# Moving one early condition unit behind the others, and adding its part of q and k as a bias

## The chip, the cores and the metric

One core of a Trainium2 chip runs the whole program. The metric is device time in microseconds of one execution. The engines are TensorE (PE; its weight loads are PEld), VectorE (DVE), ScalarE (ACT), GpSimd (POOL) and SyncE (SP), which issues most DMAs. All numbers are fp32.

## The reference, cut to what matters

```python
cond = jax.nn.silu(c)
mod = cond @ ada_w[l] + ada_b[l]
sh1, sc1, g1, sh2, sc2, g2 = jnp.split(mod[:, None, :], N_MOD, axis=-1)

xm = x * (1 + sc1) + sh1
proj = xm @ w_in[l]
q, k, v, z, gate_logits = jnp.split(proj, [...], axis=-1)
...
mix = jnp.sum(gates * branches, axis=2) @ w_out[l]
x = layer_norm(DEEPNORM_ALPHA * x + g1 * mix, ln1_g[l], ln1_b[l])
hm = x * (1 + sc2) + sh2
f = grouped_moe(hm, ...)
x = layer_norm(DEEPNORM_ALPHA * x + g2 * f, ln2_g[l], ln2_b[l])
```

x is 256 tokens by 2048 channels, c one vector of 2048. The weights of the condition, `ada_w`, are six parts (shift 1, scale 1, gain 1, and the same for the second sub-layer) of 2048 x 2048. `w_in` is 2048 x 9216; the experts, 16 of them, follow in the second sub-layer and take most of the time.

## The kernel before, in words

All weights pass once through a ring of three slots in SBUF, in units of 4 MiB (2048 rows x 512 columns, loaded as two halves of 2 MiB). SyncE issues the loads in the order of a list, `STREAM`; before it loads a unit it waits until the unit that had the slot is used (`unit_used`). The loads run one after the other on one queue, so the list is also the order in which they land.

A *condition unit* (`ada`) gives 512 numbers of the condition. `ADA_UNITS` names the units as (part, block j): block j is the j-th quarter of the 2048 channels, 0 to 3. Some units are multiplied on TensorE (`ada_multiply`, 16 products of a 128x32 weight with 512 columns, four of them side by side in the array, then a copy by ScalarE), others on VectorE (`ada_part`, 16 steps over 128x512; `ADA_EARLY_DVE` lists them). In both cases `ada_step` then sums over the partitions with four tiny products against a column of ones, and `ada_take` on VectorE adds the bias of the condition.

The first eight units are scale 1 and shift 1 of the four blocks. When both of a block are there, VectorE makes the four chunks of `xm` of that block, in place in `region_a` (`xmT`), with one fused multiply and add each. A *row block* (`rows`, r) holds 512 rows of `w_in` for q columns 0 to 511, 512 to 1023 and k columns 0 to 511 (`BY_ROWS` = 3 units, 3 MiB); TensorE multiplies it with the four chunks of xm of block r into six banks (six jobs, `row_step`), which add up over r = 0 to 3. ScalarE then copies the six banks to `qT` and `kT` (`evict`). Row blocks 1 and 3 don't lie in the ring but in `region_b` and `region_d`, the second after the first is used (`ODD_ROWS`).

```python
ADA_UNITS = [(m, j) for j in range(4) for m in (SC1, SH1)] + [(m, j) for m in (G1, SC2, SH2, G2) for j in range(4)]
ADA_EARLY_DVE = (3, 5, 7)
...
for _r in range(4):
    STREAM += [("ada", 2 * _r), ("ada", 2 * _r + 1), ("rows", _r)]
```

Behind row block 3 the other units of `w_in` come, here called w3 (z, first half), w4 (z, second half), w5 (v, first half) by their number in `W_UNITS`, and between them the condition units of the later parts, ada8, ada9 and so on. w3 to w6 and the gate units are multiplied with a Strassen scheme (`prod`): seven products M1 to M7 of half size, for which POOL combines quarters of the weight in the ring (`combine`), VectorE sums blocks of xm (`block_sums`, into `region_x`) and VectorE and ScalarE put the results together. M1 of w3 uses the bank of the first job, so it waits for its eviction.

Behind w4, SyncE also stores a small table of position biases from `region_f` to DRAM, spread out for 128 partitions (`store_bias_rows`, the *Toeplitz store*, L632). The next loads, ada9 and w5, are queued behind it; ada9 waits until all products of w3 are done.

## Time and profile before

| what | value |
|---|---|
| median of 3 runs | 1768.33 us (1766.83 to 1769.42) |
| the profiled execution | 1769.38 us, its span 1767.7 us |
| granted TensorE clock, mean | 0.933 |
| TensorE busy | 1510.8 us, 85% |
| VectorE, ScalarE, POOL busy | 584.6, 188.8, 362.5 us |
| moved by DMA | 629.55 MB, mean 356 GB/s |
| the chain that ended last | PE 63%, DMA 31% |

Times below count from the start of the span. The busy share is a mean over stages with different limits: the front (to about 150 us: condition, q and k), the rest of the first sub-layer (to about 760 us) and the experts. The change touches the front alone. A matmul in fp32 shows as two records in the trace, so 16 products read x32. In a timeline row, the bracket at the end is the time that the engine stood still before it and what released it.

### The profile page before, as it was taken

To read this page: it belongs to the slowest core of one execution; us is meant where nothing else is said; L and a number is where in the kernel's file an instruction comes from. 1 tells how busy PE (TensorE), PEld (TensorE's weight loads), DVE (VectorE), ACT (ScalarE), POOL (GpSimd) and SP (SyncE) were. 2 spreads that over 40 slices of the span, in tenths; PEclk is the share of its full clock that TensorE was granted. 3 is DMA by queue.
4 is the path that set the end of the run, shared out by engine and by line. 5 is a ranking of instruction groups with operands and counts; after the bars stand their busy time and mean duration, and the time that the engine had idled before them with its cause. 6 is when DMAs were issued, how large, how long until landed. Compare 5 with 4: busy or idle time off the path is not lost.

```text
span 1767.7 us, 27610 instructions
## 1 busy us (share of the span) xinstructions
PE 1510.8 (85%) x12032; PEld 1000.0 (57%) x12032; DVE 584.6 (33%) x1095; ACT 188.8 (11%) x456; POOL 362.5 (21%) x161
## 2 busy tenths in 40 slices
PE   7799999999999999986699955798976666898558
PEld 6588788888888878653444522433433324335223
DVE  0453557877576243431111211113011110212013
ACT  0001012200001100041100100100101001001002
POOL 0005630187677877300000000000000000000000
PEclk9899999999999999988899988898998778899889
DMA  9997896588778654549997899998999999999996
GB/s 386 424 425 218 347 386 263 236 335 353 315 313 351 285 208 179 233 164 427 428 410 280 333 425 427 425 427 356 386 426 426 425 428 426 419 416 414 427 425 266
DMA packets 50926, 629.55 MB, mean 356 GB/s; under 512 B 5763, under 2 KB 8228, under 8 KB 11840
## 3 DMA queue, kind: packets, MB, share of 16 engines
q1 hardware_dynamic: 49192, 621.32, 85.0%
q10 hardware_dynamic: 1560, 5.80, 0.8%
q8 instruction: 123, 2.02, 0.5%
q14 instruction: 51, 0.42, 0.1%
HBM read 623.43 MB, written 3.67 MB: 355 GB/s over the span
## 4 chain that ended last, share of the span: by engine, by line
PE 63%; DMA 31%; issue 2%; DVE 2%; POOL 1%; SPq 1%; ACT 0%; DVEq 0%; ACTq 0%; POOLq 0%
PE bank L1635 23%; PE bank L925 14%; DMA ring<-in_w_up_gate 10%; DMA ring<-in_w_down 9%; PE bank L1397 8%; PE bank L954 6%; DMA region_g<-in_w_up_gate 5%; PE bank L1473 4%; DMA region_g<-in_w_down 4%; DMA ring<-in_ada_w 2%; PE bank L888 2%; PE bank L966 2%; DMA ring<-in_w_in 1%; POOL ring L773 1%; PE bank L961 1%
## 5 line engine op out<-in xcount | busy, mean ns | idle before, releaser
L773 POOL TENSOR_TENSOR ring<-ring 128x1024 f32<-128x1024 f32 x152 | 360.0, 2396 | 329.4 <-DMA ring<-in_w_in 226.7
L925 PE MATMUL bank<-ring,region_b 128*32 128x256 f32 (+1 forms) x3104 | 305.5, 477 | 120.3 <-DMA ring<-in_w_up_gate 94.5
L925 PEld LDWEIGHTS bank<-ring,region_b 128*32 128x32 f32 (+1 forms) x3104 | 129.1, 129 | 278.9 <-issue 142.6
L954 PE MATMUL bank<-ring,region_f 128*32 128x256 f32 (+1 forms) x1920 | 171.0, 449 | 56.3 <-DMA ring<-in_w_down 56.2
L1635 PE MATMUL bank<-ring,region_a 128*128 128x256 f32 x768 | 171.4, 380 | 2.7 <-DVE region_e L2406 2.2
L1635 PE MATMUL bank<-ring,region_x 128*128 128x256 f32 x768 | 170.4, 379 | 0.9 <-issue 0.8
L1635 PEld LDWEIGHTS bank<-ring,region_a 128*128 128x128 f32 x768 | 145.3, 190 | 25.5 <-issue 5.2
L1635 PEld LDWEIGHTS bank<-ring,region_x 128*128 128x128 f32 x768 | 145.3, 190 | 21.1 <-issue 1.1
L954 PEld LDWEIGHTS bank<-ring,region_f 128*32 128x32 f32 (+1 forms) x1920 | 71.2, 122 | 140.8 <-issue 63.8
L2721 DVE TENSOR_TENSOR work<-work,bank 128x128 f32<-128x128 f32 (+1 forms) x32 | 10.3, 321 | 423.1 <-ACT work L1900 423.1
L2208 DVE SCALAR_TENSOR_TENSOR bank<-ring,condT,bank 128x512 f32<-128x512 f32 x192 | 144.8, 754 | 5.8
L1397 PE MATMUL bank<-region_a,ring 128*128 128x256 f32 x384 | 84.9, 379 | 0.0
L1397 PEld LDWEIGHTS bank<-region_a,ring 128*128 128x128 f32 x384 | 72.3, 190 | 10.3 <-issue 1.0
L2658 DVE TENSOR_TENSOR region_a<-bank,region_a 128x512 f32<-128x512 f32 x88 | 54.6, 683 | 67.9 <-PE bank L966 67.9
L2208 DVE SCALAR_TENSOR_TENSOR ada_rows<-ring,condT,ada_rows 128x512 f32<-128x512 f32 x86 | 64.6, 751 | 6.7 <-DMA ring<-in_ada_w 3.8
L1900 ACT ACTIVATE work<-bank 128x128 f32<-128x128 f32 (+1 forms) x32 | 9.7, 304 | 491.4 <-PE bank L925 491.4
L925 PE MATMUL bank<-region_g,region_b 128*32 128x256 f32 (+1 forms) x448 | 45.2, 485 | 19.0 <-DMA region_g<-in_w_up_gate 17.5
L888 PE MATMUL bank<-region_e,region_x 128*128 128x128 f32 x512 | 58.9, 276 | 1.0 <-DVE region_e L2558 1.0
L888 PEld LDWEIGHTS bank<-region_e,region_x 128*128 128x128 f32 x512 | 58.5, 194 | 1.8 <-DVE region_e L2558 1.8
L925 PE MATMUL bank<-ring,region_c 128*32 128x256 f32 x896 | 51.8, 381 | 0.0
L1811 ACT ACTIVATE region_b<-bank,modcol 128x128 f32<-128x128 f32 x128 | 48.2, 457 | 27.1 <-PE bank L888 27.1
L1473 PE MATMUL bank<-region_a,ring 128*128 128x256 f32 x192 | 44.4, 387 | 1.7 <-DVE region_a L2235 0.9
(262 smaller groups left out, 1299.9 us busy)
## 6 DMA issues: line engine op xcount, KB each, us to landing
ring<-in_w_up_gate SPq DMA_DIRECT2D x111, 2048.0 KB, 29.5
ring<-in_w_down SPq DMA_DIRECT2D x56, 2048.0 KB, 20.8
ring<-in_ada_w SPq DMA_DIRECT2D x44, 2048.0 KB, 11.8
ring<-in_w_in SPq DMA_DIRECT2D x31, 2048.0 KB, 14.0
region_g<-in_w_up_gate SPq DMA_DIRECT2D x16, 2048.0 KB, 26.1
ring<-in_w_branch SPq DMA_DIRECT2D x8, 2048.0 KB, 14.6
ring<-in_w_out SPq DMA_DIRECT2D x8, 2048.0 KB, 10.5
region_g<-in_w_down SPq DMA_DIRECT2D x8, 2048.0 KB, 30.5
```

The source lines that it names most:

```text
L773: ins = pool.tensor_tensor(quarter(s, *out)[:, k:k + 4, :], quarter(s, *in0)[:, k:k + 4, :], quarter(s, *in1)[:, k:k + 4, :], op)
L888: last = nc.tensor.matmul(psum[SUM_BANKS[b]][:, kk * P:(kk + 1) * P], x1[:, a, k * P:(k + 1) * P], hot[:, a, 2 * pair:2 * pair + 2, :].rea ...
L925: last = nc.tensor.matmul(bank_of(x, j)[n * c:n * c + n, 0:2 * m], tokens(x, 8 * half + k), w[:, k % 4, :, m * c:m * c + m], start=(half = ...
L954: last = nc.tensor.matmul(bank_of(x, q)[n * c:n * c + n, 0:m], hidT[x][:, k, :], w[:, k % 4, m * c:m * c + m], start=(k == 0), stop=(k == ...
L961: last = nc.tensor.transpose(psum[5][:, b * P:(b + 1) * P], src[:, b * P:(b + 1) * P], ident)
L966: return nc.tensor.matmul(bank, ones_t[n * c:n * c + n, a, :], y[n * c:n * c + n, :], start=True, stop=True, tile_position=(n * c, 0))
L1397: return nc.tensor.matmul(out, lhsT, rhs, start=start, stop=stop)
L1473: last = nc.tensor.matmul(bank[:, h * T:(h + 1) * T], w[:, c * P:(c + 1) * P], xmT[:, k, :], start=k == 0 and h == 0, stop=k == KC - 1, sk ...
L1635: last = nc.tensor.matmul(bank, lhs[:, k, :], rhs[:, k, :], start=fresh and k == 0, stop=k == half - 1, skip_group_check=True)
L1811: ins = act.activation(xe[:, k, pair * P:(pair + 1) * P], psum[SUM_BANKS[b]][:, kk * P:(kk + 1) * P], ACT.Identity, scale=modcol[:, 2 * KC ...
L2208: ins = dve.scalar_tensor_tensor(out=row if k == KC - 1 else dst, in0=w[:, k, :], scalar=condT[:, k:k + 1], in1=so_far, op0=ALU.mult, op1= ...
L2658: return dve.tensor_tensor(dst, bank[:, :].rearrange("p (a n) -> p a n", a=TT), dst, ALU.add)
```

## The change

The unit (SH1, 1), shift 1 of block 1, moves behind all other early condition units and behind row block 3; the other early units get new numbers. Block 1 of xm is now only scaled (x times 1 + scale) when its row block is multiplied. Row blocks 1 and 3 no longer share a place: 3 lies in `region_x` and `region_c`, and 1 stays in `region_b` and `region_d`.

When the late shift is known, VectorE puts its 512 numbers into a padded weight (`shift_pad`) and adds them to xm of block 1, which the later units read. TensorE multiplies the padded weight with the three pieces of row block 1 that are still on chip (`late_multiply`), ScalarE copies each result (128x512, bank 6), and `late_step` sums it over the partitions. VectorE copies the 12 columns to `late_bias`, and only then ScalarE evicts q and k, now in 12 pieces of 128x256, each with its column as a bias. M1 of w3 also waits for xm of block 1 with its shift. SyncE's list keeps its length: w3 is entry 12 in both.

```diff
-ADA_UNITS = [(m, j) for j in range(4) for m in (SC1, SH1)] + [(m, j) for m in (G1, SC2, SH2, G2) for j in range(4)]
+ADA_UNITS = [(SC1, 0), (SH1, 0), (SC1, 1), (SC1, 2), (SH1, 2), (SC1, 3), (SH1, 3), (SH1, 1)] + [(m, j) for m in (G1, SC2, SH2, G2) for j in range(4)]
-ADA_EARLY_DVE = (3, 5, 7)
+ADA_EARLY_DVE = (4, 6, 7)
+LATE_BLOCK = 1
+LATE_SHIFT = ADA_UNITS.index((SH1, LATE_BLOCK))
...
 for _r in range(4):
-    STREAM += [("ada", 2 * _r), ("ada", 2 * _r + 1), ("rows", _r)]
+    STREAM += [("ada", _a) for _a in range(ADA_FIRST) if ADA_UNITS[_a][1] == _r and _a != LATE_SHIFT] + [("rows", _r)]
+STREAM.append(("ada", LATE_SHIFT))
...
+        late_rows = [work[:, 0:UW], work[:, UW:2 * UW], work2[:, 0:UW]]
...
-            v_part = region_b[:, :] if odd else slot(n)[:, 0:8 * UW]
-            z_part = region_d[:, :] if odd else slot(n)[:, 8 * UW:12 * UW]
+            v_part = (region_b, region_x)[ODD_ROWS.index(n)][:, :] if odd else slot(n)[:, 0:8 * UW]
+            z_part = (region_d, region_c)[ODD_ROWS.index(n)][:, :] if odd else slot(n)[:, 8 * UW:12 * UW]
...
             load_unit_half(RING, 0)
-            load_unit_half(RING + 1, 0)
             sp.wait_ge(ada_mm, 2)
             load_unit_half(RING, 1)
-            load_unit_half(RING + 1, 1)
-            for n, (kind, i) in list(enumerate(STREAM))[RING + 2:]:
+            for n, (kind, i) in list(enumerate(STREAM))[RING + 1:]:
...
-                        if i >= 2:
-                            sp.wait_ge(rows_used, 2 * (i - 2) + part + 1)
...
+            pool.memset(shift_pad[:, :], 0.0).then_inc(s_pad, 1)
...
+                        if r == 3 and (i, m) == (2, 1):
+                            ada_step(LATE_SHIFT)
...
+            def late_multiply(i):
+
+                wv, wz = row_parts(AT["rows", LATE_BLOCK])
+                w = (wz[:, 0, :] if i == 2 else wv[:, i, :]).rearrange("p (k n) -> p k n", k=4)
+                if i > 0:
+                    pe.wait_ge(late_row, i)
+                for c in range(4):
+                    last = nc.tensor.matmul(psum[6][32 * c:32 * c + 32, :], shift_pad[:, 32 * c:32 * c + 32], w[:, c, :],
+                                            start=True, stop=True, tile_position=(0, 32 * c))
+                last.then_inc(late_mm, 1)
+
+            def late_step(i):
+
+                pe.wait_ge(late_row, i + 1)
+                for c in range(4):
+                    last = mm(psum[7][:, 4 * i + 4 + c:4 * i + 5 + c], late_rows[i][:, c * P:(c + 1) * P], ones[:, 0:1],
+                              True, True)
+                last.then_inc(late_sum, 1)
+
+            pe.wait_ge(ada_acc, early_by_pe(ADA_FIRST - 1))
+            pe.wait_ge(pad_ready, 1)
+            late_multiply(0)
+            late_multiply(1)
+            late_step(0)
+            late_multiply(2)
+            late_step(1)
+            late_step(2)
...
                     if s == 0:
                         pe.wait_ge(act_emptied, 1)
+                        pe.wait_ge(xm_ready, KC + 4)
...
-                if kind == "q":
-                    ins = act.activation(qT[:, chunk:chunk + 2, :], pair, ACT.Copy)
+                if i < BY_ROWS:
+                    act.wait_ge(late_ready, 1)
+                    dst = qT if kind == "q" else kT
+                    for c in range(2):
+                        col = 4 * i + 2 * m + c
+                        ins = act.activation(dst[:, chunk + c, :], pair[:, c, :], ACT.Identity,
+                                             bias=late_bias[:, col:col + 1])
...
+            for i in range(BY_ROWS):
+                act.wait_ge(late_mm, i + 1)
+                act.activation(late_rows[i], psum[6][:, :], ACT.Copy).then_inc(late_row, 1)
...
+                if a == LATE_SHIFT:
+
+                    dve.wait_ge(ada_out, a + 1)
+                    dve.wait_ge(s_pad, 2)
+                    pad = shift_pad[:, :].rearrange("p (k c) -> p k c", c=32)[:, :, 0]
+                    dve.tensor_copy(pad, dst).then_inc(pad_ready, 1)
+                    for k in range(4 * j, 4 * j + 4):
+                        dve.tensor_scalar(xmT[:, k, :], xmT[:, k, :], modcol[:, KC + k:KC + k + 1], None,
+                                          ALU.add).then_inc(xm_ready, 1)
+                    dve.wait_ge(late_sum, BY_ROWS)
+                    dve.tensor_copy(late_bias[:, :], psum[7][:, 4:4 + 4 * BY_ROWS]).then_inc(late_ready, 1)
+                elif (m, j) == (SC1, LATE_BLOCK):
...
-            dve.wait_ge(xm_ready, KC)
+            dve.wait_ge(xm_ready, KC + 4)
             block_sums(xmT, KC // 2, xm_sums, xm_summed)
```

The queue of SyncE, from the load of x for block 1 on, before the change. L668 loads halves of units, L699 the two parts of a row block, L626 a quarter of x:

```order
L626 DMA region_a<-in_x_T 128x1024
L668 DMA ring<-in_ada_w 128x4096 x4
L699 DMA region_b<-in_w_in 128x2x2048
L699 DMA region_d<-in_w_in 128x2048
L626 DMA region_a<-in_x_T 128x1024
L668 DMA ring<-in_ada_w 128x4096 x4
L699 DMA ring<-in_w_in 128x2x2048
L699 DMA ring<-in_w_in 128x2048
```

And the same place now, with the names of the semaphores that SyncE waits for; the lines are those of the changed kernel (L679, L706 and L637 for the same three):

```order
L637 DMA region_a<-in_x_T 128x1024
L679 DMA ring<-in_ada_w 128x4096 [waits first_chunk_multiplied]
L679 DMA ring<-in_ada_w 128x4096 [waits ada_multiplied_by_pe]
L706 DMA region_b<-in_w_in 128x2x2048
L706 DMA region_d<-in_w_in 128x2048
L637 DMA region_a<-in_x_T 128x1024 [waits row_block_parts_multiplied]
L679 DMA ring<-in_ada_w 128x4096 x2
L679 DMA ring<-in_ada_w 128x4096 [waits ada_multiplied_by_pe]
L679 DMA ring<-in_ada_w 128x4096
L706 DMA ring<-in_w_in 128x2x2048
L706 DMA ring<-in_w_in 128x2048
```

Ahead of row block 1 (`region_b`, `region_d`) two halves are loaded now, where four were; and the unit behind it, (SC1, 2), waits for the products of row block 0, in whose slot it goes.

TensorE's order at the end of row block 3, before, up to the first products of w3 (L1473 are the products of the row blocks, L1635 the Strassen products):

```order
L1397 MATMUL bank<-ones,ada_rows 128x1 x4
L1473 MATMUL bank<-region_a,region_b 128x256 x32
L1473 MATMUL bank<-region_a,region_d 128x256 x16
L1635 MATMUL bank<-ring,region_a 128x256 x16
L1635 MATMUL bank<-ring,region_x 128x256 x24
```

And now (L1483, L1675 in the changed kernel; L1552 are the products of the padded shift):

```order
L1405 MATMUL bank<-ones,ada_rows 128x1 x4
L1483 MATMUL bank<-region_a,region_x 128x256 x32
L1483 MATMUL bank<-region_a,region_c 128x256 x8
L1405 MATMUL bank<-ones,ada_rows 128x1 x4
L1483 MATMUL bank<-region_a,region_c 128x256 x8
L1552 MATMUL bank<-region_b,shift_pad 32x512 x8
L1405 MATMUL bank<-ones,work 128x1 x4
L1552 MATMUL bank<-region_d,shift_pad 32x512 x4
L1405 MATMUL bank<-ones,work 128x1 x8
L1675 MATMUL bank<-ring,region_a 128x256 x16
L1675 MATMUL bank<-ring,region_x 128x256 x24
```

The sums of the late unit came into row block 3, ahead of its last eight products, and 24 products of the late bias stand between row block 3 and the first Strassen product.

## Rows read from the trace of the kernel before

**Rows 1.** The page, part 2: GB/s moved in the 40 slices of 44.2 us each.
```profile
GB/s 386 424 425 218 347 386 263 236 335 353 315 313 351 285 208 179 233 164 427 428 410 280 333 425 427 425 427 356 386 426 426 425 428 426 419 416 414 427 425 266
```

**Rows 2.** Timeline, VectorE, 46 to 184 us: start us, us, instruction, idle before and releaser.
```profile
46.50 0.48 DVE L2203 TENSOR_SCALAR ada_rows<-ring,condT 128x512 f32<-128x512 f32 x1 [5.34 <-DMA ring<-in_ada_w]
...
56.34 6.26 DVE L2208 SCALAR_TENSOR_TENSOR ada_rows<-ring,condT,ada_rows 128x512 f32<-128x512 f32 x8 [3.85 <-DMA ring<-in_ada_w]
...
79.81 0.48 DVE L2203 TENSOR_SCALAR ada_rows<-ring,condT 128x512 f32<-128x512 f32 x1 [13.54 <-DMA ring<-in_ada_w]
80.33 11.78 DVE L2208 SCALAR_TENSOR_TENSOR ada_rows<-ring,condT,ada_rows 128x512 f32<-128x512 f32 x15
...
108.00 0.49 DVE L2203 TENSOR_SCALAR ada_rows<-ring,condT 128x512 f32<-128x512 f32 x1 [11.59 <-DMA ring<-in_ada_w]
...
183.54 0.75 DVE L2195 TENSOR_SCALAR bank<-region_g,square 128x512 f32<-128x512 f32 x1 [8.26 <-DMA ring<-in_ada_w]
```

**Rows 3.** Timeline, TensorE, 44 to 204 us, same columns.
```profile
44.92 1.92 PE L1429 MATMUL bank<-ring,region_g 128*32 128x512 f32 x16
51.40 3.35 PE L1429 MATMUL bank<-ring,region_g 128*32 128x512 f32 x16 [4.55 <-DMA ring<-in_ada_w]
54.68 1.13 PE L1473 MATMUL bank<-region_a,ring 128*128 128x256 f32 x4
55.65 0.95 PE L1397 MATMUL bank<-ones,ada_rows 128*128 128x1 f32 x8
...
62.82 1.84 PE L1397 MATMUL bank<-ones,ada_rows 128*128 128x1 f32 x8 [5.25 <-DVE modcol L2166]
65.45 16.98 PE L1473 MATMUL bank<-region_a,region_b 128*128 128x256 f32 x64 [0.79 <-DVE region_a L2175]
...
95.58 14.05 PE L1473 MATMUL bank<-region_a,ring 128*128 128x256 f32 x64 [0.79 <-DVE region_a L2175]
...
121.03 0.95 PE L1397 MATMUL bank<-ones,ada_rows 128*128 128x1 f32 x8
122.78 14.05 PE L1473 MATMUL bank<-region_a,region_b 128*128 128x256 f32 x64 [0.79 <-DVE region_a L2175]
...
143.57 7.07 PE L1635 MATMUL bank<-ring,region_a 128*128 128x256 f32 x32
...
195.18 7.14 PE L1635 MATMUL bank<-ring,region_a 128*128 128x256 f32 x32 [2.24 <-DVE region_e L2406]
203.08 10.60 PE L1635 MATMUL bank<-ring,region_x 128*128 128x256 f32 x48 [0.75 <-issue]
```

**Rows 4.** Timeline, the queue of SyncE, 122 and 168 us.
```profile
122.11 0.83 SPq L632 DMA_DIRECT2D toe_dram<-region_f  x1
167.94 4.65 SPq L668 DMA_DIRECT2D ring<-in_ada_w  x2
```

**Rows 5.** Windows of 4 us: busy by engine (instructions), TensorE clock, DMA share, GB/s.
```profile
152.00:156.00 4.00, 4.00 (x20) 3.54 (x19) 3.82 (x6) 0.00 (x0) 3.92 (x2) 1.00 0.45 50
176.00:180.00 4.00, 4.00 (x20) 3.54 (x19) 0.00 (x0) 0.00 (x0) 3.86 (x3) 1.00 0.93 373
```

**Rows 6.** The chain that ended last, 168 to 203 us: start us, us, what.
```profile
168.32 4.28 SPq L668
...
176.25 21.92 DMA ring<-in_w_in
...
198.31 4.68 POOL ring L773 x2
```

**Rows 7.** DMA issues: an 8 KB load at the start; last column: us to landing.
```profile
cT<-in_c_T SPq DMA_DIRECT2D x1, 8.0 KB, 1.7
```

**Rows 8.** Windows of 1 us, columns as in rows 5.
```profile
51.00:52.00 1.00, 0.60 (x4) 0.20 (x8) 0.96 (x2) 0.00 (x0) 0.00 (x0) 0.50 1.00 426
...
54.00:55.00 1.00, 1.00 (x10) 0.30 (x3) 0.00 (x0) 0.17 (x1) 0.00 (x0) 0.84 0.94 393
```

**Rows 9.** Timeline, ScalarE: an activation of 128x256 with a bias.
```profile
256.27 0.49 ACT L2047 ACTIVATE work<-work,small 128x256 f32<-128x256 f32 x1
```

More of the change, by code:

```diff
@@ L316, in program @@
         counts = sb("counts", NE, I32)
+        shift_pad = sb("shift_pad", 4 * 32)
+        late_bias = sb("late_bias", 4 * BY_ROWS)
         psum = [ctx.enter_context(nc.psum_tensor(f"bank{i}", [P, 512], F32)) for i in range(8)]
@@ L423, in program @@
         half_used = sem("half_unit_used")
+        pad_ready = sem("late_shift_padded")
+        late_mm = sem("late_shift_multiplied")
+        late_row = sem("late_shift_row_taken")
+        late_sum = sem("late_shift_summed")
+        late_ready = sem("late_bias_ready")
         s_c = sem("c_loaded")
@@ L1407, in ada_step @@
                     pe.wait_ge(ada_acc, early_by_pe(a) if a < ADA_FIRST else later_rows(a))
+                if a == ADA_FIRST:
+                    pe.wait_ge(late_ready, 1)
                 if a <= ADA_FIRST:
@@ L1508, in _ @@
             first_rows_part(3, row_jobs[5:]).then_inc(rows_used, 1)
-            ada_step(3)
             for r in range(1, 4):
@@ L1517, in _ @@
                         if r < 3 and (i, m) == (2, 0):
-                            ada_multiply(2 * r + 2)
+                            ada_multiply(2 * r + 1)
                         if r < 3 and (i, m) == (2, 1):
-                            ada_step(2 * r + 2)
+                            ada_step(2 * r + 1)
+                        if r == 3 and (i, m) == (2, 1):
+                            ada_step(LATE_SHIFT)
                         if (i, m) == (2, 0):
@@ L1531, in _ @@
                 if r < 3:
-                    ada_step(2 * r + 3)
+                    ada_step(2 * r + 2)
+            def late_multiply(i):
[21 more added lines that the diff above has]
+            late_step(2)
             def part(i, m, h):
@@ L2169, in ada_take @@
                 ins.then_inc(ada_out, 1)
-                if m == SH1:
+                if a == LATE_SHIFT:
[9 more added lines that the diff above has]
+                elif (m, j) == (SC1, LATE_BLOCK):
+                    dve.wait_ge(ada_out, a + 1)
+                    dve.wait_ge(s_xT[j], 16)
+                    for k in range(4 * j, 4 * j + 4):
+                        dve.tensor_scalar(xmT[:, k, :], xmT[:, k, :], modcol[:, k:k + 1], None,
+                                          ALU.mult).then_inc(xm_ready, 1)
+                elif m == SH1:
                     dve.wait_ge(ada_out, a + 1)
@@ L2237, in _ @@
             for a in range(2, ADA_FIRST):
-                if a + 1 in ADA_EARLY_DVE:
+                if a + 1 in ADA_EARLY_DVE and a + 1 != LATE_SHIFT:
                     ada_part(a + 1, range(KC))
+                if a == LATE_SHIFT:
+                    ada_part(a, range(KC))
                 ada_take(a)
```

## The prediction

> **What bounds the kernel now.** I read the page's slices first, then the queues in order of time around the change (VectorE, TensorE, SyncE), then the chain that ended last, which says something else than they do.
>
> The first three slices move 386 to 425 GB/s, the fourth 218 [rows 1]. Up to about 150 us the front lives on its loads. VectorE starts on a 2 MiB half of a condition unit when it lands: at 46.50, and at 56.34, with one other half landing between, so 4.92 us for each. At that rate the 9.5 MiB queued from there to the half of 79.81 need 23.4 us (seen: 23.47), and the next 11.5 MiB, to 108.00, 28.3 (28.19) [rows 2]. So the queue never runs dry in this stretch, and landings can be dated by counting bytes.
>
> TensorE has two long waits in the front, 4.55 us before 51.40 and 5.25 before 62.82; block 1 starts at 65.45. After that it waits under 1 us at a time up to 192.94: blocks 2 and 3 start at 95.58 and 122.78, the first Strassen product at 143.57 [rows 3]. So the front looks like a TensorE that is fed late and then runs full.
>
> Further on the loads lead again. The Toeplitz store is issued at 122.11, behind weight unit w4 [rows 4]; while it runs alone the DMA engines are 0.45 busy at 50 GB/s [rows 5]. The loads of ada9 and w5 are issued from 167.94, and SyncE then stands in one issue for 4.28 us, to 172.6; w5's second half is in flight for 21.92 us from 176.25, POOL starts on it at 198.31 and takes 4.68 us for the combination [rows 4, 6] that TensorE needs at 203.08. TensorE has waited 2.24 us at 195.18 (for VectorE, which got ada9 only at 183.54) and 0.75 at 203.08 [rows 2, 3]. **So there TensorE is 2.99 us ahead of the loads**, and what it does before counts only beyond that.
>
> **The change, part by part.**
>
> *Loads.* The moved unit (SH1, block 1; 4 MiB, 9.84 us) lands last of the early ones. By bytes: second half of (SC1,1) at 46.5 (was 51.4), rows 1 complete at 53.9, their first 2 MiB at 51.4; (SC1,2) 65.0; (SH1,2) halves 69.9 and 74.9; rows 2 82.3; (SC1,3) 93.3; (SH1,3) halves 98.3 and 103.2; rows 3 110.6 (was 120.4); the late unit 115.5 and 120.4. Then w3 as before. No byte is added ahead of the store, so w4, the store, ada9 and w5 land when they did: zero, as long as SyncE issues in time.
>
> *SyncE's waits.* (SC1,2) now goes into the slot of rows 0 and must wait for their last product, with everything behind it on SyncE. (SC1,1)'s product starts at 44.92; without its wait for data both halves take 2 x 1.92, to 48.8; then 1.13, the step of 0.95, and the last product, partly overlapped: 51.5 [rows 3]. An 8 KB load on an empty queue landed after 1.7 us [rows 7]; rows 1 last to 53.9, so the issue must come by 52.2. Margin 0.7 us: no gap. The later waits end well before the queue would be empty: (SH1,3)'s at 82.2 against 93.3, the late unit's at 106 against 110.6, w3's at 110.6 against 120.4, w4's at 127.8 against 140.1.
>
> *Block 1.* It starts at 51.5 instead of 65.45. A block takes 27.20 us (95.58 to 122.78), of which the last step and its hand-over are 1.75 (121.03 to 122.78) [rows 3], so 25.45, to 77.0. There TensorE must wait for VectorE's row of (SH1,2), 16 steps of 0.48 + 11.78 us [rows 2], from 69.9 to 82.2. With 1.75, block 2 starts at 83.9 (was 95.58).
>
> That wait of 5.2 us is about as long as the one before 62.82. After the wait that ended at 51.40 the granted clock was 0.50, the 1.2 GHz level, and back at 0.84 by 54 to 55 [rows 8]; the 64 products after the second wait took 16.98 us, against 14.05 later [rows 3]. So up to 2.9 us for block 2. The Trainium skill (TensorE: Matmul & The Clock Gate, "HAM oscillation — how this bites in real kernels") says that a long wait for data re-throttles the array and that the next piece of work then starts cold. The trace agrees at 51.40; by that rule the 2.9 would be paid in full here, by the row with the short wait, 2.24 before 195.18, not at all.
>
> *Blocks 2 and 3.* TensorE is at the last step of block 2 at 109.4 to 112.3; VectorE is through (SH1,3) at 98.3 + 12.3 = 110.6. Block 3 starts at 112.3 to 114.1. It takes 20.79 as before (122.78 to 143.57) and 0.8 for the late unit's step that now lies in it; VectorE has that row at 127.8, in time. End: 133.9 to 135.7.
>
> *The late bias.* Three rounds of four narrow products: eight records, where 16 took 1.92, so 0.96; then the hand-over through ScalarE's copy, 0.9 as from 54.75 (end of the product of 51.40) to the step at 55.65 [rows 3]. The small sums of rounds one and two lie under the next copies. 3 x 1.86 + 0.8 for the last sum: 6.4. VectorE's copy and two evictions with a bias, 0.49 each for 128x256 [rows 9], free the first bank: 1.4 with hand-overs. So 7.8 us stand between block 3 and the first Strassen product: 141.7 to 143.5, against 143.57. Nothing in the trace shows this chain whole. Its ends: 5 us, if the rounds overlap better and only the first eviction counts, and 11, if the clock is at 1.2 GHz for all of it; with them 138.9 to 146.7.
>
> *What is pushed behind it.* The other evictions, 12 of about 0.4, end before the first two products do (7.07 us [rows 3]). The block sums come after the bias now, and only the first of them is wanted, 7 us later. Four multiplies and four adds for four fused operations lie in waits of VectorE. Were these covers gone, they would cost under 5 us, and they go only if the first products start earlier than the bias, which they can't. The memset at the start: nothing.
>
> *Sum.* TensorE is 0 to 2 us earlier at 143.57 and has 2.99 us of slack up to 203.08; either way it meets the same w5. Change: **0**. The profiled execution took 1769.38 us, 1.05 above the median 1768.33 of the runs; in its terms 1769.4, as a median 1768.3. About 0.2%, 3.5 us, is what a measurement of this kernel can tell from no change.
>
> **Rivals.**
>
> *A, the lead is passed on (13%).* ada9 waits for the end of the first weight unit. If that ends 2 us earlier and w5's landing follows, everything does: 1766.3; with the late chain at its short end, 4.7 us, 1763.6. For it: SyncE issued at 167.94, just when TensorE let it. Against it: it then stood until 172.6, and the full rate came only after 176 [rows 4 to 6], so the store held the engines, not the issue. The Trainium skill (DMA: Bandwidth & Descriptors, "Queues, rings and completion order") says that each DMA engine takes its descriptors in ring order; the rate of 50 GB/s at 0.45 busy fits engines that hold the store first. By that rule A gives nothing.
>
> *B, the clock falls at the longer wait (17%).* Before 195.18 TensorE would idle up to 2 us longer than 2.24. The wait of 4.55 brought the 1.2 GHz level, that of 2.24 did not. At that level the next products cost 1.85 (half of the 3.7 us from 51 to 54.7) to 2.9 more, less the 0.75 that TensorE waits at 203.08: 1769.4 to 1770.5.
>
> *C, a gap in the loads (10%).* Place: (SC1,2)'s wait for the last product of rows 0. If TensorE runs at 1.2 GHz there, as it did from 51, the 6.6 us from 44.92 become up to 11, the issue comes at 54 to 56, past the 52.2 that decides, and the loads stand still for 2 to 4 us. Every landing up to w5 is later by as much: 1770.3 to 1772.3, slower than before, and up to 1774 with B on top.
>
> *D, block 1 does not come forward (5%).* If rows 1 land no earlier, the late chain of 7.8 us is simply added: 4.8 beyond the slack, 1773.1. The bytes queued ahead of them speak against it.
>
> **How the numbers follow.** The forecast has 55%: 1768.3, with the scatter of the runs, 1766.8 to 1769.4. Faster by over 0.2% is the far end of A: 6%. Slower by over 0.2% is the upper part of C, D, and the late chain at its long end with B: 11%. Within: 83%. The range, 1765.4 to 1771.6, takes in most of A, B, and the lower part of C.
>
> **What would show it.** Right: block 1's products start near 51.5, block 3's near 113, the first Strassen product at 141 to 144; the full rate still comes back at 176, POOL still starts on w5 near 198.3, and TensorE's waits before 203 add up to more than 2.99. Wrong: POOL starts there clearly earlier (A); the granted clock is 0.50 after 195 (B); the rate dips near 54 (C); block 1 starts after 60 (D).

## The result, and the profile after

The changed kernel took 1773.01 us (median of 16 runs) where the kernel before took 1767.72 beside it: ratio 1.0028, 95% interval 1.0021 to 1.0035, so 4.9 us **slower** (3.7 to 6.2). One of the 16 runs, 1803 us at a lower clock, counts in the median and not in the ratio. No change was predicted, with 11% for slower by over 0.2%. The profiled execution took 1773.53 us, its span 1771.8.

TensorE after the change, on the timeline (start us, us, instruction; in brackets the idle time before it and what ended it):

```profile
44.60 1.92 PE L1439 MATMUL bank<-ring,region_g 128*32 128x512 f32 x16
46.76 1.92 PE L1439 MATMUL bank<-ring,region_g 128*32 128x512 f32 x16 [0.24 <-DMA ring<-in_ada_w]
...
50.39 1.11 PE L1483 MATMUL bank<-region_a,ring 128*128 128x256 f32 x4
51.59 14.08 PE L1483 MATMUL bank<-region_a,region_b 128*128 128x256 f32 x64
...
84.03 1.84 PE L1405 MATMUL bank<-ones,ada_rows 128*128 128x1 f32 x8 [6.79 <-DVE modcol L2214]
86.66 15.83 PE L1483 MATMUL bank<-region_a,ring 128*128 128x256 f32 x64 [0.80 <-DVE region_a L2241]
...
115.64 14.05 PE L1483 MATMUL bank<-region_a,region_x 128*128 128x256 f32 x64 [0.80 <-DVE region_a L2241]
...
137.42 1.06 PE L1552 MATMUL bank<-region_b,shift_pad 128*32 128x512 f32 x8
...
142.18 1.95 PE L1405 MATMUL bank<-ones,work 128*128 128x1 f32 x16
145.37 8.59 PE L1675 MATMUL bank<-ring,region_a 128*128 128x256 f32 x32 [1.24 <-issue]
...
196.10 7.14 PE L1675 MATMUL bank<-ring,region_a 128*128 128x256 f32 x32
204.00 1.32 PE L1675 MATMUL bank<-ring,region_x 128*128 128x256 f32 x5 [0.76 <-issue]
```

The wait of 4.55 us before 51.40 [rows 3] has become one of 0.24, and block 1 starts at 51.59 instead of 65.45: the change does what it says. But the next wait is 6.79 us, block 2 takes 15.83 us behind it, and the first Strassen product starts at 145.37, 1.80 later than before, at half clock at first (8.59 us against 7.07). VectorE gets the result of that first group 3.31 us later (153.99 against 150.68). At 196.10 TensorE does not wait at all, where it had waited 2.24 [rows 3]; at 204.00 it is 0.92 later than before.

The queue of SyncE (timeline), and 4-us windows around it (busy by engine with instructions, TensorE clock, DMA share, GB/s):

```profile
51.53 0.33 SPq L637 DMA_DIRECT2D region_a<-in_x_T  x1
51.90 2.08 SPq L679 DMA_DIRECT2D ring<-in_ada_w  x4
...
171.25 4.81 SPq L679 DMA_DIRECT2D ring<-in_ada_w  x2
```
```profile
48.00:52.00 4.00, 3.91 (x26) 2.71 (x19) 1.30 (x5) 0.60 (x1) 0.00 (x0) 1.00 0.93 387
52.00:56.00 4.00, 4.00 (x20) 3.52 (x19) 0.00 (x0) 0.00 (x0) 0.00 (x0) 1.00 0.93 313
```

(SC1,2) is issued at 51.90, and the rate falls to 313 GB/s in the window behind it. Adding up the sizes of the trace's DMA packets, the loads reach 57 MiB at 146.4 us, at 144.9 before: the queue had a gap of 1.5 us. POOL starts on w5 at 199.24 instead of 198.31 [rows 6]:

```profile
199.24 7.17 POOL L781 TENSOR_TENSOR ring<-ring 128x1024 f32<-128x1024 f32 x3 [10.38 <-DMA ring<-in_w_in]
```

That +0.93 stays up to 640 us (0.93 to 1.04): the front costs 0.9 us, not 4.9. Behind it, in parts that the change does not touch, the profiled execution loses 1.7 us at 646, 1.2 at 778 and 2.0 at 795, counted by when VectorE starts the same instructions. Of the 5.9 us that it is late at 800, 4.1 are left at its end. At the first two steps TensorE's granted clock was lower than before (0.67 against 1.00 in 644 to 648, 0.50 against 0.93 in 774 to 778). The step at 778 tells nothing of the change: two kernels below that lack all of it, b_pad64 and b_late, have it too (1.1 and 1.25 us). The third step is a wait. TensorE's timeline there, after the change and before it:

```profile
791.90 1.05 PE L933 MATMUL bank<-ring,region_b 128*32 128x256 f32 x11
794.34 6.67 PE L933 MATMUL bank<-ring,region_b 128*32 128x256 f32 x117 [1.38 <-issue]
```
```profile
787.99 7.11 PE L925 MATMUL bank<-ring,region_b 128*32 128x256 f32 x128
795.04 0.44 PE L961 MATMUL bank<-square,region_e 128*128 128x128 f32 x2
```

"issue" is a wait that the profile has no releaser for: 1.38 us in the middle of a group of products that ran through before.

### The profile page after: what moved, and what is told of

Its sections match the earlier page's. It is cut to its first block, busy times and chain, and to the rows that moved or that the text cites. A ratio compares the mean times of both kernels' runs of the same rounds, so it can differ in the third digit from the quotient of the medians.

```text
span 1771.8 us, 27730 instructions
## 1 busy us (share of the span) xinstructions
PE 1519.2 (86%) x12080; PEld 1005.7 (57%) x12080; DVE 588.7 (33%) x1101; ACT 191.2 (11%) x465; POOL 361.6 (20%) x162
## 4 chain that ended last, share of the span: by engine, by line
PE 62%; DMA 30%; issue 3%; DVE 3%; POOL 1%; SPq 1%; ACT 0%; DVEq 0%; ACTq 0%; POOLq 0%
PE bank L1675 23%; DMA ring<-in_w_up_gate 16%; PE bank L933 14%; DMA ring<-in_w_down 11%; PE bank L1405 9%; PE bank L962 6%; PE bank L1483 3%; DMA ring<-in_ada_w 2%; PE bank L974 2%; PE bank L896 1%; DMA ring<-in_w_in 1%; POOL ring L781 1%; DVE ada_rows L2274 1%; PE bank L969 1%; PE bank L1091 1%
## 5 line engine op out<-in xcount | busy, mean ns | idle before, releaser
L1675 PE MATMUL bank<-ring,region_a 128*128 128x256 f32 x768 | 172.9, 382 | 1.7 <-issue 1.2
L1675 PE MATMUL bank<-ring,region_x 128*128 128x256 f32 x768 | 170.4, 379 | 0.9 <-issue 0.8
L1675 PEld LDWEIGHTS bank<-ring,region_a 128*128 128x128 f32 x768 | 146.3, 191 | 24.7 <-issue 4.1
L1675 PEld LDWEIGHTS bank<-ring,region_x 128*128 128x128 f32 x768 | 145.3, 190 | 21.1 <-issue 1.1
L1483 PE MATMUL bank<-region_a,ring 128*128 128x256 f32 x192 | 45.5, 394 | 1.7 <-DVE region_a L2301 0.9
```

The source lines that it names most:

```text
L1483: last = nc.tensor.matmul(bank[:, h * T:(h + 1) * T], w[:, c * P:(c + 1) * P], xmT[:, k, :], start=k == 0 and h == 0, stop=k == KC - 1, sk ...
L1675: last = nc.tensor.matmul(bank, lhs[:, k, :], rhs[:, k, :], start=fresh and k == 0, stop=k == half - 1, skip_group_check=True)
```

## The experiments

Times over the kernel before are its ratio's interval times 1767.7 us. Three theories stood against each other. **Gap**: the hole in the loads is passed on. **Front**: TensorE comes out of the front late. **Code**: the change adds 24 small products (96 TensorE instructions: the traces show 48 matmul and 48 weight-load records more, two of each to a product) and one wait, and what follows lies elsewhere in TensorE's program.

**b_code**: the kernel before with inert instructions.

```diff
+            for c in range(24):
+                mm(psum[6][:, 64 + c:65 + c], ones[:, :], ones[:, 0:1], True, True)
             ada_step(3)
```

and nine tiny activations on ScalarE ahead of the evictions, six copies of one column on VectorE ahead of the block sums, a small memset on POOL.

> The kernel before, with as many inert instructions as the change adds, where engines wait anyway: 24 tiny products in TensorE's wait before block 1, 9 tiny activations, 6 tiny VectorE copies, one memset; nothing reads them. Theory of the gap (the loads stand still near 54 us and arrive later ever after) and theory of the late chain (TensorE uses up its slack before 203 us): no change, 1767.7 within 1.5. Theory of the code (the instructions behind the front lie elsewhere, and the engines wait longer for them in the expert part): slower by 3 to 5 us, with more time marked as issue in TensorE's waits.

Measured: 1.0029 (1.0016 to 1.0041), +5.1 us: the whole loss, without the change. But it does not tell Code from Front: where I had put them the 48 records stretched over 8.74 us, from 60 us on at half clock, so that the first Strassen result came 3.41 us late as well, and the loads were 1.4 us late at 57 MiB. The wait near 793 is there (1.46 us).

**a_xahead**: the changed kernel without the gap; x goes ahead of the wait.

```diff
+                if n == RING + 2:
+                    x_part(2)
+                    x_part(3)
                 if kind != "rows":
                     unit_used(sp, n - RING)
```

(the two later issues of x are gone).

> The changed kernel, with the quarters of x for blocks 2 and 3 (0.5 MiB each, 2.5 us of loading) issued ahead of SyncE's wait for the last product of row block 0, so that the loads have no gap near 54 us. Theory of the gap: the dip to 313 GB/s in 52 to 56 us goes, POOL starts on w5 about 1 us earlier than 199.24, and 1 to 1.5 of the 5.3 us come back (1771.5 to 1772). Theory of the late chain: TensorE is as late as before at 196, nothing comes back (1773). Theory of the code: nothing comes back either.

Measured: 1.0031 (1.0020 to 1.0042), +5.5 us. The windows show that the gap is gone (418, 438 and 422 GB/s from 48 to 60 us), and so is most of the 0.9 at 203, of which 0.3 stays. The time does not follow; the wait near 793 is 1.45 us. **Gap falls** as the cause of more than a part of 1 us.

**a_nochain**: the changed kernel without the late bias.

```diff
-            late_multiply(0)
...
-            late_step(2)
...
+                if kind == "q":
+                    ins = act.activation(qT[:, chunk:chunk + 2, :], pair, ACT.Copy)
```

> The changed kernel without the late bias: row block 1 is not multiplied with the shift, q and k are copied out without a bias and as soon as their sums are done (their part from the late shift is left out); the order of the loads stays. Theory of the late chain: the first Strassen product starts near 137.6 in place of 145.37, TensorE has slack again before 203, and the time comes back to what the gap leaves, 1768.5 to 1769.5. Theory of the gap alone: POOL still starts on w5 at 199.2 and the time stays at 1773. Theory of the code: part of the added instructions is gone, anything between.

Measured: 0.9972 (1762.01 us), but that time compares nothing: q and k are others, and it runs 26705 instructions where the kernel before runs 27610, which I take to be other tokens at the experts. Its front can be read. TensorE's timeline, then POOL's:

```profile
187.72 1.02 PE L1405 MATMUL bank<-ada_rows,ones 128*128 128x512 f32 x2
196.54 9.69 PE L1666 MATMUL bank<-ring,region_a 128*128 128x256 f32 x31 [7.80 <-DVE region_e L2455]
```
```profile
199.84 18.90 POOL L781 TENSOR_TENSOR ring<-ring 128x1024 f32<-128x1024 f32 x8 [18.52 <-DMA ring<-in_w_in]
```

TensorE is 4.2 us earlier than before at 150 us, and then waits 7.80 us. A lead of TensorE is worth nothing at 195, as predicted. Its loads were 2.5 us late at 57 MiB, and POOL starts on w5 1.53 us later than before (198.31 [rows 6]): that lateness is passed on although TensorE is early.

**b_xload**: the kernel before with half a MiB more to load ahead of block 1's units.

```diff
+            sp.dma_start(region_c[:, 0:4 * T], x_T_d[:, 0:4 * T]).then_inc(s_again, 16)
```

> The kernel before, with 0.5 MiB of x loaded once more ahead of the condition unit of block 1 (1.23 us of loading; nothing uses it), so that everything behind it comes 1.2 us later, TensorE and loads alike. If a later front is simply passed on: 1768.9, 1.2 slower. If the later parts make more of a small shift (clock, order of the loads against TensorE in the expert part): 3 us slower or more. If it is swallowed later: 1767.7.

Measured: 1.0007 (0.9997 to 1.0016), no wait near 793. The first Strassen product came 1.34 us later (144.91 against 143.57), within the slack. In time it decides nothing: the interval (-0.5 to +2.8 us) holds both no change and the 1.2 us of a front that is passed on.

**b_pe0**: code alone. The 24 products stand at the start of TensorE's program.

```diff
+            pe.wait_ge(s_ones, 2)
+            for c in range(24):
+                mm(psum[6][:, 256 + c:257 + c], ones[:, :], ones[:, 0:1], True, True)
             first_multiply(0)
```

> The kernel before with 24 inert one-column products as the first thing that TensorE does (it stands idle until 9.5 us there); nothing else is touched, so the front keeps its times. If the loss comes from where TensorE's instructions lie in its program (theory code): 1771 to 1774 us, with a wait of some 1.4 us without a releaser near 793 us, which the kernel before has not and the two kernels with 24 added products had. If it comes from a front that is late (theory front): 1767.8 us and no such wait.

Measured: 1.0017 (1.0008 to 1.0026), +3.0 us. The products delayed the first multiply to 15.65 us, but by 183 us the kernel was within 0.2 us of the one before. The wait came as expected:

```profile
788.06 1.05 PE L925 MATMUL bank<-ring,region_b 128*32 128x256 f32 x11
790.82 6.67 PE L925 MATMUL bank<-ring,region_b 128*32 128x256 f32 x117 [1.71 <-issue]
```

**b_late**: lateness alone, without an instruction more on TensorE.

```diff
             for a in range(2, ADA_FIRST):
+                if a == 3:
+                    dve.wait_ge(ada_sum, 4)
+                    for c in range(4):
+                        link(dve.memset(work[:, :], 0.0))
                 ada_take(a)
```

> The kernel before, in which VectorE sets a scratch tile to zero four times before it takes the shift of block 1, so that TensorE starts block 1 some 2.5 to 5 us later; no instruction is added to TensorE. Theory code: 1767.8 us, no wait without a releaser near 793 us. Theory front: block 1 at 68 to 70 us instead of 65.5, the first Strassen product 2.5 to 5 us later, and 1771 to 1773 us.

Measured: 1.0011 (1.0002 to 1.0020), +1.9 us, no wait near 793. Neither theory's number. Block 1 starts 4.98 us late, the first Strassen product 5.05 [rows 3]:

```profile
70.43 5.03 PE L1473 MATMUL bank<-region_a,region_b 128*128 128x256 f32 x11 [5.56 <-DVE region_a L2175]
...
148.62 7.07 PE L1635 MATMUL bank<-ring,region_a 128*128 128x256 f32 x32
```

At 203 the kernel is 2.4 us late and stays so to 640. That is 5.05 less the slack of 2.99, 2.06, to within 0.4: **a late front is passed on, but not in full**. This run does not say by which road. Its loads were late as well, by 2.66 us at 57 MiB, and the first packet of the Toeplitz store left 3.03 us later than before (150.39 against 147.36); a store that pins the loads (my reason for the slack) passes its own lateness on, too.

**b_wide**: the store that pins the loads, spread out.

```diff
-        toe_row = region_f[0:H, 0:TOE]
+        toe_row = region_f[0:2 * H, 0:TOE]
...
-                rows = toe_row.rearrange("h (o j) -> h o j", o=1).to_broadcast([H, P, TOE])
-                sp.dma_start(toe_dram[:, :, :], rows).then_inc(s_toed, 16)
+                rows = toe_row.rearrange("h (o j) -> h o j", o=1).to_broadcast([2 * H, P // 2, TOE])
+                sp.dma_start(toe_dram.rearrange("h (a b) j -> (h a) b j", a=2), rows).then_inc(s_toed, 16)
...
+                link(dve.tensor_copy(twice[:, :].rearrange("b (h a) -> b h a", a=2)[:, :, a], rel[:, :]))
```

> The kernel before with the row of the Toeplitz store held in 16 partitions instead of 8, each storing half as many copies, to spread it over more DMA engines. If the store pins the loads of 176 to 203 us (my reason for no change): the stretch at 50 GB/s (150 to 168 us) becomes half as long, TensorE's wait at 195 us goes, TensorE is about 3 us earlier at 203 us, and the time is 1764.8 us if that is passed on to the end, 1767.8 us if later loads swallow it. If the store is bound by something else than its number of engines: no change at all.

Measured: 0.9981 (0.9971 to 0.9990), 1764.83 us, **3.4 us faster** than the kernel before. Its windows (columns as above), then TensorE's timeline:

```profile
152.00:156.00 4.00, 4.00 (x20) 3.54 (x19) 3.82 (x6) 0.00 (x0) 4.00 (x2) 1.00 0.88 100
...
164.00:168.00 4.00, 4.00 (x21) 3.51 (x20) 1.12 (x3) 0.00 (x0) 1.77 (x1) 1.00 0.00 0
168.00:172.00 4.00, 4.00 (x20) 3.54 (x19) 3.41 (x6) 0.80 (x2) 0.77 (x1) 1.00 0.83 303
172.00:176.00 4.00, 4.00 (x21) 3.51 (x20) 1.32 (x3) 1.93 (x2) 3.89 (x2) 1.00 1.00 426
```
```profile
191.70 1.02 PE L1398 MATMUL bank<-ada_rows,ones 128*128 128x512 f32 x2
192.56 7.07 PE L1636 MATMUL bank<-ring,region_a 128*128 128x256 f32 x32
199.47 6.85 PE L1636 MATMUL bank<-ring,region_x 128*128 128x256 f32 x31
```

The store now moves at 100 GB/s where it moved at 50 [rows 5], with double the DMA share, 0.88 for 0.45, and is through by about 161 us. The engines then stand empty until SyncE issues ada9 at 167.72, so now TensorE's progress sets the issue, not the store. VectorE gets ada9 8.5 us earlier (175.07), both waits of TensorE are gone, and it is 2.62 us earlier at 195, 3.61 at 203 and 4.1 at 300: the 2.99 us of slack, cashed, and 1.1 us more. The Trainium skill (DMA: Bandwidth & Descriptors, "Why a DMA increments its semaphore by 16 and not by 1") says that a DMA uses the largest number of engines, at most 16, that divides the slowest dimension of both its patterns; by that the store used 8 and now uses 16, and both shares agree.

**a_wide**: the same store in the changed kernel.

> The changed kernel with the same wider store. If the pin is what hid the change's front: with it gone the 1.8 us that the first Strassen product starts later show at 203 us (1.5 to 2 us later than in the kernel before with the wider store), and the time is 1.8 us plus the loss behind 640 us over that kernel's. If the front does not matter even then: only the loss behind 640 us, some 3 to 5 us over it.

Measured: 1.0025 (1.0015 to 1.0035), +4.4 us over the kernel before and some 7.8 over b_wide. With the pin gone the late front shows in full: 4.4 us behind b_wide at 150 us, and still 4.4 at 390. That is more than the 1.5 to 2 that I had expected, since the clock fell at the first Strassen product here too. The wait near 793 is back (1.39 us).

**a_pad40, b_pad64, b_pad16, a_wide_pad40**: code again, now by its position. The trace has TensorE's program arriving in DMA packets of 16 KB (by their times I take them for TensorE's), 123 of them before the change and 124 after, on the queue that the page after the change has as (packets, MB, share of 16 engines):

```profile
q8 instruction: 124, 2.03, 0.5%
```

Each of the four kernels has inert products at the start, as many as its name says (4 instructions each), as narrow ones that take little time:

```diff
+            for c in range(40):
+                q = c % 4
+                nc.tensor.matmul(psum[6][32 * q:32 * q + 32, 256 + c // 4:257 + c // 4], ones[:, 0:32], ones[:, 0:1],
+                                 start=True, stop=True, tile_position=(0, 32 * q))
             first_multiply(0)
```

> The changed kernel with 40 inert one-column products (4 instructions each, 160) at the start of TensorE, which is idle there until 9.5 us. The change itself adds 96 TensorE instructions and one wait; with these it is 257, and TensorE's instructions come from memory in packets of 16 KB, 256 instructions of 64 bytes if a packet holds nothing else. Theory packet (the loss behind 700 us is a packet that comes too late, by where the packets' borders fall): the wait without a releaser near 793 us is gone, and the time is 1 to 3 us below that of the changed kernel, 1769.5 to 1771.5; about 1 us over the kernel before stays, the later loads. Theory count (more instructions are slower as such, or the front alone is the loss): 1773 us or above.

> The kernel before with 64 inert products at the start of TensorE: 256 instructions, a whole packet. Theory packet: no wait without a releaser near 793 us, time that of the kernel before (1767 to 1769 us), though more is added than in the kernel that had 96 instructions there and lost some 3 us. Theory count: 1773 us or above.

> The kernel before with 16 inert products at the start of TensorE: 64 instructions, a quarter of a packet. Theory packet gives no time beforehand (the borders fall elsewhere than in either kernel), only that the time goes with the waits without a releaser that its profile shows near 700 to 900 us: 1768 us without one, 1770 to 1771 with one of 1.4 us. Theory count: 1770 us with no such wait.

> The changed kernel with the wider Toeplitz store and the 40 inert products at the start. Theory packet: the wait near 793 us goes and with it 1 to 3 us of the 1772.4 us of the wider store alone; what stays over the kernel before with the wider store (1764.8 us) is the 4.4 us that the first Strassen results came later there, so 1769 to 1771 us. Theory count: 1772.4 us or above.

Measured: a_pad40 1.0016 (1.0007 to 1.0025), +2.8 us; b_pad64 1.0002 (0.9993 to 1.0011), no difference; b_pad16 1.0022 (1.0013 to 1.0031), +3.9; a_wide_pad40 1.0006 (0.9997 to 1.0015), +1.1, where without the products it was +4.4. TensorE's timeline in b_pad64, with 256 instructions more than the kernel before, and in b_pad16, with 64 more:

```profile
788.22 7.11 PE L925 MATMUL bank<-ring,region_b 128*32 128x256 f32 x128
795.27 0.44 PE L961 MATMUL bank<-square,region_e 128*128 128x128 f32 x2
```
```profile
789.12 1.05 PE L925 MATMUL bank<-ring,region_b 128*32 128x256 f32 x11
791.54 6.67 PE L925 MATMUL bank<-ring,region_b 128*32 128x256 f32 x117 [1.37 <-issue]
```

256 instructions more cost nothing, 64 cost 3.9 us, and 160 more take about 2 us away from the changed kernel. **Count falls; position is what is left.** a_wide_pad40 came out a little below the 1769 to 1771 us that I had expected. a_pad40 came out at +2.8, above the 1 that I gave it for the front: SyncE issued (SC1,2) at 52.96 instead of 51.90, the gap in the loads grew to 2.5 us, and TensorE and POOL waited for it:

```profile
198.05 7.14 PE L1680 MATMUL bank<-ring,region_a 128*128 128x256 f32 x32 [0.81 <-DVE region_e L2479]
```
```profile
201.19 18.92 POOL L781 TENSOR_TENSOR ring<-ring 128x1024 f32<-128x1024 f32 x8 [11.36 <-DMA ring<-in_w_in]
```

POOL starts 2.88 us later than before, though TensorE's first Strassen result was 4.31 us late, 1.32 beyond the slack: **the loads' own lateness is passed on beside TensorE's.** The 40 products did not hold up the first multiply (9.39 against 9.57 in the changed kernel); the second waited for its load (17.41 against 16.03), and I don't know why.

**a_xah_pad40**: both causes taken away at once.

> The changed kernel with its last two parts of x issued before SyncE's wait (no gap in the loads) and with the 40 inert products at the start that bring TensorE's added instructions to a whole packet. If the 4 to 5 us of the change are these two and nothing else, both are gone: no later than 0.5 us at 203 us, no wait without a releaser near 793 us, and the time of the kernel before, 1767 to 1768.5 us. If something else of the change costs (the late chain, the clock behind the wait of 6.8 us, the added work of ScalarE and VectorE): 1769.5 to 1772 us.

Measured: 1.0011 (1.0002 to 1.0020), +1.9 us; no wait near 793, but 0.9 us late from 203 on; the loads were still 0.75 us late at 57 MiB. In between the two expectations: the position's part is gone and most of the rest is that 0.9; the interval (0.4 to 3.5) leaves room for some 1 us more that the change may cost elsewhere.

All kernels together. "Late" is how much later than in the kernel before (401.9 us) the loads reach 128 MiB in the profiled execution, which says what the front passes on; it is counted from the packets. b_xload and a_nochain, which load or compute something else, are left out.

| kernel | TensorE instructions added | late, us | wait near 793, us | time over before, us |
|---|---|---|---|---|
| b_wide | 0 | -4.1 | none | -3.4 |
| b_pad64 | 256 | -0.8 | none | +0.4 |
| a_wide_pad40 | 257 | +0.8 | none | +1.1 |
| a_xah_pad40 | 257 | +0.9 | none | +1.9 |
| b_late | 0 | +2.4 | none | +1.9 |
| a_pad40 | 257 | +2.9 | none | +2.8 |
| b_pe0 | 96 | +0.3 | 1.71 | +3.0 |
| b_pad16 | 64 | -0.2 | 1.37 | +3.9 |
| a_wide | 97 | +0.4 | 1.39 | +4.4 |
| the change | 97 | +0.9 | 1.38 | +4.9 |
| b_code | 96 | +1.1 | 1.46 | +5.1 |
| a_xahead | 97 | +0.4 | 1.45 | +5.5 |

Time less lateness is 0.4 us on average in the six kernels without the wait (-0.5 to 1.2) and 4.0 in the six with it (2.7 to 5.1). So, as a difference of two means, the position costs 3.6 us and the front 0.9; the other 0.4 have no cause here and lie within the noise of the times (some 1.5 us each way). Two limits of this. Where code and data lie in memory, which may change from build to build, was not varied by itself; that all six kernels with 64, 96 or 97 instructions lose and none of the six with 0, 256 or 257 does speaks against chance. And the profiled executions do not show the loss to the end: those of b_pe0, b_pad16 and a_wide have the wait near 793 and a step of 2.0 to 2.3 us with it, but are within 0.6 us of the kernel before again by 1250, and took 1769.04, 1767.21 and 1768.48 us, no more than that of the kernel before (1769.38) and 2.4 to 3.9 less than the medians of their own kernels. So the wait is a mark of the position; the 3.6 us rest on the medians.

## Why the prediction was wrong

**Landings by counting bytes: right.** Row block 1 was predicted complete at 53.9 and landed at 54.00; its products were predicted at 51.5 and started at 51.59.

**"Margin 0.7: no gap": wrong.** The last product of rows 0 ended when predicted, and the issue came at 51.90, before the 52.2 from which I let the gap begin. Yet the rate fell to 313 GB/s. The mis-sized term is how long before the end of its last transfer the queue has to be fed again: 1.7 us came from one 8 KB load on an idle queue [rows 7]. Five kernels with this order of loads issue (SC1,2) between 51.55 and 52.96, and in each the loads at 57 MiB are late by the issue less 50.2 to 50.4 (a_wide 51.55 and 1.22, the change 51.90 and 1.49, a_pad40 52.96 and 2.52). By that, an estimate, the queue wanted its next load by 50.3, 3.7 us before the last landing at 54.00. The trace shows a part of why: the sixteen parts of that last transfer landed one by one from 51.74 on. Rival C named the place, not the reason (TensorE at half clock), and its 2 to 4 us were too many; that later landings follow was right, and accounts for 0.6 of the 0.93 us at 203, which go when the gap goes (a_xahead).

**Blocks 2 and 3: late by the gap and by the clock.** Block 2 was predicted at 83.9 and started at 86.66: the row that it waits for was late by the gap, and its small step took 1.84 us where 0.95 is usual. I had said 0 to 2.9 us for the clock behind the long wait; it took 1.78 (15.83 against 14.05). Block 3 came at 115.64 instead of 112.3 to 114.1. This is dearer than by the row with the short wait (nothing) and cheaper than the 2.9. The rule of the Trainium skill that the prediction cites there (TensorE: Matmul & The Clock Gate, "HAM oscillation — how this bites in real kernels": after a long wait for data the next work starts cold) agrees in kind; the trace shows some 60% of the 2.9.

**The late chain: right as a size.** 7.8 us between block 3 and the first Strassen product were predicted; from 137.42 to 145.37 it is 7.95. It began 1.7 us after the latest time that I had given for the end of block 3 (135.7), so the first product came at 145.37 instead of 141.7 to 143.5. That this product would then run at half clock (1.5 us more) was not in it either: the chain had kept TensorE idle for 0.72 and 1.24 us at a time and busy with small products only.

**The slack of 2.99 us: right for TensorE, with a second road beside it.** The 3.31 us that TensorE is late at 150 shrink to 0.93 at 203, and to 0.3 where the loads are on time (a_xahead, 3.47 late at 150). A lead of 4.2 us is worth nothing (a_nochain), and when the store is spread, 2.6 us come out at 195 and 4.1 by 300 (b_wide). But loads that were 2.5 us late ahead of the store came 1.5 and 2.9 us late on w5 (a_nochain, with TensorE early, and a_pad40), and the prediction had none late. Rival A did not happen. Nor did B where I had put it: the products at 196.10 took 7.14 us, as before. Rival D's 1773.1 us is the measured time by luck: its condition, block 1 not coming forward, did not hold.

**"Sum: 0": wrong, and this is the step that failed.** The sum priced the added instructions by their own time and by what hid them. It had no term for what 97 more TensorE instructions do to all that lies behind them in the program. That term was 3.6 of the 4.9 us, and the place where the traces show some of it, near 793, is more than 600 us behind the last changed instruction. b_pe0 and b_pad16 lose without any of the change, b_pad64 does not; a_pad40 and a_wide_pad40 show the loss going away again. The rest of the 4.9 is the front: 0.9 us, from the gap and from TensorE's lag beyond its slack. The profile of before could have raised the question, though not given the size: its chain already had five "issue" waits of 1.5 to 7.9 us in the expert part.

What stays open is the way from the position to the time. The step near 793 is 2.0 us of the 3.6, and three of the profiled executions have made it good by their end; what the other executions lose, and where, no trace shows. The same packets may come late elsewhere, but the waits without a releaser farther on differ from one profiled execution to the next by more than that. Nor is the mechanism shown in detail. In the changed kernel TensorE takes a branch at 790.70, an instruction packet is fetched at 792.0 while the wait begins at 792.95, and the next packet follows 3.5 us later; before, the branch is at 786.79, the fetch at 788.1, the next one 9.9 us later. The other kernels divide in the same way: the next packet follows after 3.8 and 3.6 us in b_pe0 and b_pad16, which have the wait, and after 9.5 and 9.8 us in b_pad64 and a_pad40, which have not. That fits a branch target that lies nearer to the end of its packet. The Trainium skill (Runtime: NRT & Kernel Launch, "Instruction fetch mechanics") says that instructions come in blocks of 16 KiB, 256 of them, fetched ahead in sequence, and that a taken branch out of the blocks at hand forces a fetch before the engine goes on; the packets of the trace agree in size, and the return of the old time at 256 instructions agrees too. Against the simple form of it speaks that the wait comes after the same 11 records whether 64, 96 or 97 instructions were added.

## What to carry to other kernels

An instruction added early can cost more by moving the code behind it than by running: before a loss of some 0.2% is put down to a mechanism, time the old kernel with as many inert instructions at a place where the engine is idle, and the new one filled up to a whole packet. A slack between an engine and its loads is a number that can be used: leads of the engine are worth nothing, lags are passed on less the slack (to within 0.2 us where the loads were on time, a_xahead), and removing what pins the loads pays the slack. Loads that are themselves late are another road: 2.5 us of them came through as 1.5 to 2.9 here, whatever TensorE did. Here the gain lay in the pin: the store from 16 partitions instead of 8 made the kernel 3.4 us faster, more than this order of the front was forecast to.

## What the runs showed of the hardware

The position of TensorE's code, as above: the kernels with 64, 96 or 97 instructions more took 3.0 to 5.5 us longer, those with 256 or 257 more about what their late loads explain. Other positions were not tried.

A broadcast store from 8 partitions kept the DMA engines 0.45 busy at 50 GB/s; from 16 partitions 0.88 at 100 GB/s.

One wait can leave the clock up or bring it down. TensorE's timeline behind the same wait of 2.73 us, before and after the change:

```profile
642.20 5.42 PE L1635 MATMUL bank<-ring,region_d 128*128 128x256 f32 x24 [2.73 <-DVE work L2406]
```
```profile
643.23 7.10 PE L1675 MATMUL bank<-ring,region_d 128*128 128x256 f32 x24 [2.73 <-DVE work L2474]
```

The windows of 644 to 648 us, before and after (columns as above), have the granted clock at 1.00 and at 0.67:

```profile
644.00:648.00 4.00, 4.00 (x20) 3.53 (x19) 0.42 (x1) 0.38 (x1) 3.61 (x2) 1.00 0.01 4
```
```profile
644.00:648.00 4.00, 4.00 (x13) 3.29 (x13) 1.01 (x1) 0.38 (x1) 1.04 (x1) 0.67 0.15 60
```

In the profiled executions it came down in the changed kernel, b_code, a_xahead, a_nochain, a_pad40 and a_xah_pad40, and stayed up in the others. With one profiled execution of each I can't say whether that is chance. It does not divide the kernels as the wait near 793 does, so it is not the position's mark; but the profiled executions in which the clock came down took 1769.6 to 1774.9 us (a_nochain left out), the others 1764.6 to 1770.2, so it may be a part of what sets one execution apart from another.
